# Final norms of the last two tiles: where the squares are kept and who sums them

**Trace summary.** The page is one execution under the profiler, slowest core; times in us unless marked ns, Lnnn a source line. Parts: engine busy times, 40 slices in busy tenths (PEclk is TensorE's granted clock), DMA queues, the critical chain, the costliest instruction groups (busy, mean ns, idle before and its releaser), DMA issues.

```text
span 3198.5 us, 46386 instructions; the slowest of 8 cores (3182.7 to 3198.5 us)
## 1 busy us (share of the span) xinstructions
PE 3016.9 (94%) x15855; PEld 1438.7 (45%) x15855; DVE 1615.2 (51%) x2760; ACT 962.3 (30%) x1634; POOL 604.3 (19%) x537
## 2 busy tenths in 40 slices
PE   6888999999898999999998999999988999999996
PEld 2334444444334444444443444454543445455453
DVE  5765433335455754343466664333444567443345
ACT  4443211123453331111333431111235433121123
POOL 2453000012331320000233330000223214000013
PEclk8999999999899999999999999999999999999998
DMA  9105123031533113031130042131143403113102
GB/s 218 14 1 80 19 35 53 1 53 20 119 98 52 27 27 53 1 53 27 27 64 8 12 69 35 19 53 27 27 76 107 92 14 53 27 27 53 19 22 106
DMA packets 115009, 151.13 MB, mean 47 GB/s; under 512 B 21344, under 2 KB 81632, under 8 KB 114528
## 3 DMA queue, kind: packets, MB, share of 16 engines
q0 software_dynamic: 78448, 103.14, 20.3%
q1 hardware_dynamic: 36336, 45.03, 4.8%
HBM read 227.20 MB, written 17.02 MB: 76 GB/s over the span
## 4 chain that ended last, share of the span: by engine, by line
PE 81%; DVE 5%; POOL 4%; DMA 4%; issue 3%; ACT 3%; another core or an unknown queue 0%; DVEq 0%; POOLq 0%; ACTq 0%; SPq 0%
PE ps L685 32%; PE ps L669 32%; PE ps L496 9%; PE ps L577 3%; POOL acc L1528 2%; PE ps L565 2%; PE ps L588 1%; DVE h_sb L1048 1%; DMA ws<-cscr 1%; PE ps L507 1%; DMA ring<-w_in_even 1%; DMA cscr<-ws 1%; POOL ws L1575 1%; ACT sqb L724 1%; DVE ws L1159 0%
## 5 line engine op out<-in xcount | busy, mean ns | idle before, releaser
L669 PE MATMUL ps<-h_sb,ring 128*128 128x512 bf16 (+4 forms) x5120 | 1049.0, 366 | 9.4 <-DVE ws L1432 3.7
L685 PE MATMUL ps<-ws,ring 128*128 128x512 bf16 (+4 forms) x5120 | 1043.0, 364 | 0.0
L1064 DVE TENSOR_TENSOR x_sb<-ps,x_sb 128x512 f32<-128x512 f32 (+4 forms) x880 | 518.2, 647 | 720.2 <-PE ps L685 687.1
L980 ACT ACTIVATE ws<-ps 128x512 f32<-128x512 f32 (+4 forms) x640 | 362.6, 568 | 1396.4 <-PE ps L669 1285.1
L669 PEld LDWEIGHTS ps<-h_sb,ring 128*128 128x128 bf16 x5120 | 502.7, 98 | 542.8 <-issue 16.0
L685 PEld LDWEIGHTS ps<-ws,ring 128*128 128x128 bf16 x5120 | 500.8, 98 | 529.8
L1432 DVE TENSOR_TENSOR ws<-ws 128x512 bf16<-128x512 f32 (+4 forms) x640 | 409.3, 654 | 452.4 <-ACT ws L980 451.3
L496 PE MATMUL ps<-h_sb,ring 128*128 128x512 bf16 (+6 forms) x2240 | 486.2, 376 | 44.9 <-DVE x_sb L1064 21.8
L496 PEld LDWEIGHTS ps<-h_sb,ring 128*128 128x128 bf16 x2240 | 221.0, 100 | 300.3 <-issue 87.8
L1503 POOL DMA_DIRECT2D ring<-w_ff x64 | 52.7, 824 | 1437.9 <-PE ps L669 1199.9
L1528 POOL TENSOR_TENSOR acc<-acc,sqb 128x512 f32<-128x512 f32 (+4 forms) x225 | 278.1, 1236 | 78.3 <-ACT sqb L724 53.4
(11 more groups left out here) (122 smaller groups left out, 1192.1 us busy)
## 6 DMA issues: line engine op xcount, KB each, us to landing
ring<-w_ff POOLq DMA_DIRECT2D x64, 1024.0 KB, 10.1
ws<-cscr SPq DMA_DIRECT2D x40, 543.0 KB, 4.6
ring<-w_in_odd POOLq DMA_DIRECT2D x10, 1024.0 KB, 13.6
yT<-ws SPq DMA_DIRECT2D x32, 256.0 KB, 2.1
ring<-w_in_even POOLq DMA_DIRECT2D x6, 1024.0 KB, 13.2
x_sb<-xin POOLq DMA_DIRECT2D x3, 2048.0 KB, 55.7
cscr<-ws SPq DMA_DIRECT2D x40, 136.0 KB
ring<-w_out_even POOLq DMA_DIRECT2D x4, 1024.0 KB, 28.8
```

Of the source, the lines that this page charges most:

```text
L669: ins = pe.matmul(PS(b, n), lhsT=RA(s, k, c % 4), rhs=hs(k, c0, n), start=(k == 0), stop=(k == KC - 1))
L685: ins = pe.matmul(PS(bs[o - o0], n), lhsT=RB(s, k % 4, o), rhs=ACTB(k, n), start=(k == 0), stop=(k == KC - 1))
L980: act.activation(out=RT(q, n), in_=PS(bank[(l, "1", p, j, c)], n), func=AF.Relu).then_inc(*AEV.inc((l, "relu", p, j, c)))
L1064: dve.tensor_tensor(out=xs(o, c0, n), in0=PS(bank[(l, *name, "mm", j, o)], n), in1=xs(o, c0, n), op=ALU.add).then_inc(*XUP.inc((l, *name, ...
```

**Starting point.**

| what | value |
|---|---|
| time, median of 3 runs | 3201.0 us (3200.09 to 3201.88) |
| time of the profiled execution | 3200.02 us |
| its span on the slowest core (core 7) | 3198.5 us |
| spans of all eight cores | 3182.7 to 3198.5 us |
| busy over the span: TensorE / VectorE / ScalarE / GpSimd | 94% / 51% / 30% / 19% |
| chain that ended last, by engine: TensorE / VectorE / GpSimd / ScalarE | 81% / 5% / 4% / 3% |
| mean granted TensorE clock, core 7 | 0.977 |

**Task.**

```python
def rms_norm(x, g):
    xf = x.astype(jnp.float32)
    y = xf * lax.rsqrt(jnp.mean(xf * xf, axis=-1, keepdims=True) + EPS)
    return (y * g.astype(jnp.float32)).astype(x.dtype)

def trunk(...):
    for layer in range(DEPTH):
        h = rms_norm(x, norm_mix_g[layer])
        ...                                   # mixer
        x = x + y
        h = rms_norm(x, norm_ffn_g[layer])
        x = x + jnp.square(jax.nn.relu(h @ w_ff1[layer])) @ w_ff2[layer]
    return rms_norm(x, final_norm_g), ...
```

**Change tried.** For the final norm of tiles 3 and 4, ScalarE writes the squares in bf16 into the tile's rows of h, which the first product of the last pass has read by then (the new wait `h_taken`). TensorE sums them with eight matmuls against ones; GpSimd does nothing for these two norms. TensorE takes tile 3's eight matmuls between the two blocks of tile 4's second product, and VectorE writes tile 3's eight rows between the additions 0 to 3 and 4 to 7 of tile 4. The helpers are renamed and generalised; ScalarE's order of work is unchanged.

```diff
@@ -359,12 +359,37 @@
 
     V_TILE, Z_TILE = {0: 3, 2: 4}, {0: 4, 2: 3}
 
-    def first_square(which, j, k):
-
-        return (DSQ if on_dve(j, k) else SQ), (0, which, j, k)
-
-    def on_dve(j, k):
-        return j == 0 and k % 2 == 1
+    def in_h(l, which, j):
+
+        return (l, which, j) in FIRST or which == "fin" and j >= NT - 2
+
+    def on_pe(l, which, j):
+
+        return in_h(l, which, j) and ((l, which, j) in FIRST or which == "fin")
+
+    def on_dve(l, which, j, k):
+
+        return l == 0 and which != "ffn" and j == 0 and k % 2 == 1
+
+    def square_of(l, which, j, k):
+        return (DSQ if on_dve(l, which, j, k) else SQ), (l, which, j, k)
+
+    def h_taken(w, l, which, j):
+
+        if which == "ffn":
+            w.wait_ge(GRP, (l, "U", j, 3) if l % 2 == 0 else (l, "Db", j, 3))
+        elif which == "fin":
+            w.wait_ge(GRP, (l, "1", 3, j, 7))
+        elif which == "mix" and l > 0:
+            w.wait_ge(GRP, (l - 1, "1", 3, j, 7))
+        elif (l, which, j) == (0, "mix", 4):
+            w.wait_ge(GRP, (0, "Zx", 0, 3))
+
+        if which == "mix" and l in V_TILE:
+            if j == V_TILE[l]:
+                w.wait_ge(OV, (l, 1))
+            if j == Z_TILE[l]:
+                w.wait_ge(ZO, (l, 0))
 
     def h_free(j):
         c0 = span(j, 0)[0]
@@ -477,9 +502,9 @@
             key = (l, which, "sq", j)
             b = newbank(key, AEV, (l, which, "ln", j))
             w.wait_ge(ONE, "ones")
-            if (l, which, j) in FIRST:
+            if on_pe(l, which, j):
                 for k in range(KC):
-                    w.wait_ge(*first_square(which, j, k))
+                    w.wait_ge(*square_of(l, which, j, k))
                     ins = pe.matmul(PS(b, n), lhsT=ones[:], rhs=hs(k, c0, n), start=(k == 0), stop=(k == KC - 1))
                 ins.then_inc(*GRP.inc(key))
                 return
@@ -686,7 +711,9 @@
                                                 stop=(k == KC - 1))
                                 if k == KC - 1:
                                     ins.then_inc(*GRP.inc((l, "ff", p, "mm", j, o)))
-                    if p == 3 and l + 1 == nlayers and j > 0:
+                        if o0 == 0 and p == 3 and l + 1 == nlayers and j == NT - 1:
+                            norm(l, "fin", j - 1)
+                    if p == 3 and l + 1 == nlayers and 0 < j < NT - 1:
                         norm(l, "fin", j - 1)
                     if p == 3 and l + 1 < nlayers and 0 < j < NT - 1:
                         norm(l + 1, "mix", j - 1)
@@ -728,9 +755,10 @@
             for k in ks:
                 ev = x_event(l, which, k, j)
                 ready = [(XUP, ev)] if ev is not None else [(XEIN, 0)] if which == "xe" else [(XIN[j], j)]
-                if (l, which, j) in FIRST:
-                    if not on_dve(j, k):
-                        w.wait_ge(*((XIN0B, 0) if (which, j) == ("mix", 0) and k >= 4 else ready[0]))
+                if in_h(l, which, j):
+                    if not on_dve(l, which, j, k):
+                        h_taken(w, l, which, j)
+                        w.wait_ge(*((XIN0B, 0) if (l, which, j) == (0, "mix", 0) and k >= 4 else ready[0]))
                         act.activation(out=hs(k, c0, n), in_=xs(k, c0, n), func=AF.Square).then_inc(*SQ.inc((l, which, j, k)))
                     continue
                 square((l, which, j, k), (sums_of(l, which, j), (l, which, j, max(k, 1))), xs(k, c0, n), n, ready)
@@ -1031,19 +1059,7 @@
                     dve.scalar_tensor_tensor(out=YB(q, n), in0=xs(k, c0, n), scalar=pt(C_FING + k), in1=NRS(r, n),
                                              op0=ALU.mult, op1=ALU.mult).then_inc(*HUP.inc((l, which, j, k)))
                     continue
-
-                if which == "ffn":
-                    w.wait_ge(GRP, (l, "U", j, 3) if l % 2 == 0 else (l, "Db", j, 3))
-                elif which == "mix" and l > 0:
-                    w.wait_ge(GRP, (l - 1, "1", 3, j, 7))
-                elif (l, which, j) == (0, "mix", 4):
-                    w.wait_ge(GRP, (0, "Zx", 0, 3))
-
-                if which == "mix" and l in V_TILE:
-                    if j == V_TILE[l]:
-                        w.wait_ge(OV, (l, 1))
-                    if j == Z_TILE[l]:
-                        w.wait_ge(ZO, (l, 0))
+                h_taken(w, l, which, j)
                 gb = (C_FFNG if which == "ffn" else C_MIXG) + l * 8
                 dve.scalar_tensor_tensor(out=hs(k, c0, n), in0=xs(k, c0, n), scalar=pt(gb + k), in1=NRS(r, n),
                                          op0=ALU.mult, op1=ALU.mult).then_inc(*HUP.inc((l, which, j, k)))
@@ -1052,7 +1068,7 @@
 
             c0, n = norm_span(0, which, j)
             for k in range(KC):
-                if on_dve(j, k):
+                if on_dve(0, which, j, k):
                     w.wait_ge(*((XEIN, 0) if which == "xe" else (XIN0B, 0) if k >= 4 else (XIN[0], 0)))
                     dve.tensor_tensor(out=hs(k, c0, n), in0=xs(k, c0, n), in1=xs(k, c0, n), op=ALU.mult).then_inc(*DSQ.inc((0, which, j, k)))
 
@@ -1436,6 +1452,11 @@
                             add_x(l, ("W",), NT - 1, range(KC))
                         else:
                             add_x(l, ("W2",), NT - 1, range(KC))
+                    if p == 3 and l + 1 == nlayers and j == NT - 1:
+                        add_x(l, ("ff", p), j, range(0, 4))
+                        norm(l, "fin", j - 1)
+                        add_x(l, ("ff", p), j, range(4, 8))
+                        continue
                     add_x(l, ("ff", p), j, range(KC))
                     if p == 0 and j < 3:
                         norm(l, "ffn", j + 2)
@@ -1538,8 +1559,12 @@
             return terms
 
         def norm(l, which, j):
-            n = norm_span(l, which, j)[1]
-            presum((l, which, j), n, sq_terms(n, [(l, which, j, k) for k in range(KC)]), (l, which, "sq", j))
+            if on_pe(l, which, j):
+                return
+            c0, n = norm_span(l, which, j)
+            keys = [(l, which, j, k) for k in range(KC)]
+            terms = [(hs(k, c0, n), (SQ, key)) for k, key in enumerate(keys)] if in_h(l, which, j) else sq_terms(n, keys)
+            presum((l, which, j), n, terms, (l, which, "sq", j))
 
         def ln_sum(l, what, j):
             n = conv_cols(l, j)
```

**Effect.** New time over old: 0.9969, so close to no change.

The kernel became faster: 3191.09 us median against 3201.0 us for the kernel before in the same set of runs; the ratio is 0.9969, with a 95% interval of 0.9954 to 0.9983. In two of the seven runs of each kernel the chip was in a slower state, with times over 3490 us, and the medians and ratios of this document are of the other runs (over all seven, the medians are 3191.83 and 3201.6 us). The profiled execution took 3189.14 us (3200.02 before).

What follows compares the result with a forecast made beforehand. TensorE was taken to bound the kernel until its last product, then the last norms; removing GpSimd's sum, net of added work, cut the span 9.4 us, from 3198.5 to near 3189.1. Forecast time 3191.6 us, range 3189.0 to 3194.6.

Steps and rivals of the forecast that it cites:

- The main cause: Behind the last product: GpSimd's sum of squares leaves the path, where TensorE waited 14.89 us; 9.4 us less in sum.
- TensorE ends 1.7 us later: Between tile 4's last two blocks: eight matmuls at 0.22 us each replace one behind them; last product ends near 3174.2.
- Tile 3's rows at 0.69 us, 5.8 us for eight: VectorE's final-norm rows: 0.69 us each without GpSimd, not 1.30; eight from 3169.1, with a short buffer wait, to 3174.9.
- Tile 4's last additions wait for the rows: VectorE after tile 3's rows: additions 4 to 7 follow at 3174.9, take 2.5 us, end at 3177.4.
- The end unchanged, 10.9 us: From tile 4's last sum matmul, at 3178.2 instead of 3187.58, to the span's end: 10.9 us as before, ending near 3189.1.
- The strongest way to the other side: Rows stay at 1.30 us, clock falls at new matmuls (second block 14 us): about 11 us lost, 3202.5 us; no own chance.

**Why the prediction was right.**

Forecast were 3191.6 us; the measured median is 3191.83 us. The stretch that the change touches, from the first matmul of tile 4's second product in the last pass to the end of the span, is called the tail here: forecast were 9.4 us less of it, and it fell from 39.98 to 30.49 us, by 9.5. That the whole time agrees within 0.3 us is in part luck, since the runs compared lie between 3189.1 and 3192.5 us.

**The main cause.** GpSimd's sum of the last tile's squares was the path behind the last product: 13.2 us lay between the end of the last addition to x and the start of the matmul that used the sum (3174.42 to 3187.58 in the profile before), 11.9 of them from GpSimd's first addition to its last. With matmuls of TensorE that follow each square, 0.9 us remain (3176.05 to 3176.92 in the profile after). That the summing engine is the cause is shown by two runs: with only tile 4's sum moved to TensorE, rows and order as before, the tail fell from 39.98 to 32.03 us (the whole change: 30.49); with the whole change but tile 4's squares summed by GpSimd, out of the same bf16 rows of h, it was 36.28 us.

**TensorE ends 1.7 us later.** The forecast was that eight matmuls between the last two blocks cost 0.22 us each where one stood behind them. The last product ended 15.70 us into the tail where it had ended at 13.98, 1.72 us later, and TensorE did not wait for tile 3's squares: they were done at 3162.27, the first block at 3164.1, and the second block took 7.07 us like the first.

**Tile 3's rows at 0.69 us, 5.8 us for eight.** They took 2.74 and 2.85 us for four, 5.92 us from the first to the last with one wait for an output buffer (1.30 us each before, beside GpSimd).

**Tile 4's last additions wait for the rows.** Forecast was a start about 0.7 us behind the end of the last product. They start at 3173.57, 0.65 us behind it; going by the first block (6.52 us from its first matmul to its first addition) their operands were ready at 3172.37, so the rows held them 1.2 us. The last matmul was forecast 19.7 us into the tail, and came at 19.7.

**The end unchanged, 10.9 us.** It took 10.68 us from the last matmul to the end of the span. The last matmul took 0.38 us where it took 0.58: the granted clock was 1.00 in it, behind a wait of 0.22 us, and 0.50 before, behind one of 14.89 us.

The strongest way to the other side had two conditions, and neither held: rows that stay at 1.30 us without GpSimd (0.69 measured), and a clock that falls at the new matmuls (granted 1.00 in the second block). Its price of 11 us was too high by the forecast's own times, since it adds what runs side by side: rows of 1.30 us from 3169.1 end at 3179.5, a block of 14 us from 3167.2 ends at 3181.2, and the last additions wait only for the later of the two, 6.3 us behind the forecast start of 3174.9; that makes about 3198 us and not 3202.5. The fall of the clock is real when the sum is late: with GpSimd summing both tiles and TensorE's sum of tile 3 between the blocks, TensorE waited 5.85 us, the granted clock behind it was 0.50, the second block took 9.09 us (not 14), and the tail grew to 41.76 us.

**What the prediction did not see** is what the new place of tile 3's rows and sum is worth. With both tiles summed by TensorE, but tile 3's sum and rows behind tile 4's work as before, the tail was 33.70 us, 3.2 more than with the change. Two waits make this up in the timelines of the two kernels. The two norms share one half of the buffer of reciprocal roots, and tile 4's ln, the first step of its roots, may not start before VectorE has written tile 3's last row: it started 1.24 us behind the end of the last matmul, released by those rows (0.15 us with the change), which is 1.1 us. And that matmul itself ended 2.0 us later in the tail (22.1 us against 20.1): ScalarE takes tile 4's squares behind tile 3's roots, so a late sum of tile 3 leaves all eight squares for the end, where the change has four of them done under the second block. The first wait was also tested: with tile 4 alone on TensorE and tile 3's rows in the old place the tail was 32.03 us, and 30.92 us once tile 4's roots went into the other half, 9.1 of the 9.5 us without moving a row. The second was read from the timelines and not run by itself.

**What to carry to other kernels.**

At the end of this kernel no product was left to cover GpSimd's sum, so a reduction that was free in the earlier tiles became the path: look at which engine the last matmul waits for, and let an engine that is idle by then, here TensorE with ones as weights, add each piece as it comes. Move the sum first, and look again. With only the last tile's sum moved, a wait for a buffer that two norms shared was next on the path, worth 1.1 us; writing the last tile's roots into the other half of the buffer removed it, and so does the new order of the rows. The new order alone, with the slow sum still there, made the last stretch 1.8 us longer. When spans of cores differ by more than the gain, measure the stretch that the change touches.

**What the runs showed of the hardware that had not been expected.**

- A wait of 5.85 us on TensorE between two blocks cost more than itself: the granted clock was 0.50 in the first 3.8 us behind it, and 32 matmuls took 9.09 us instead of 7.07. In the kernel after, the clock was 1.00 through both blocks.
- GpSimd's addition of 128x512 took 1.36 us with two f32 operands and 1.25 us with one in bf16 (three additions each with the gaps between them, no rows of VectorE beside them).
- Both engines pay when VectorE's rows and GpSimd's additions run side by side: 1.30 against 0.69 us a row, 1.61 against 1.38 us an addition.
